# A hybrid state-space, pooling, convolution and feed-forward step on eight cores: modulation weights through eight slots, and four chunks of them moved behind the last weighing

## The chip, the cores and the metric

The kernel runs on all 8 cores of one Trainium2 chip. Each core computes its own 128 latent and 16 context tokens and sends nothing to the others. The metric is device time in microseconds (us) of the slowest core; lower is better.

## What is computed

One layer (DEPTH = 1, model width 1024) of a diffusion backbone over 1024 latent and 128 context tokens, in fp32:

```python
mod = silu(cond) @ ada_w + ada_b              # 1024 -> 6*1024: sh1, sc1, g1, sh2, sc2, g2
h = rmsnorm(x, norm1_g) * (1 + sc1) + sh1
z = h @ w_in                                  # 1024 -> 1280, split in three
y_ssm  = S5 scan, both directions (32 groups, 64 complex states each), gelu, GLU
y_pool = centred windows 2/4/8/16, linear, scale
y_conv = GLU, depthwise conv of 31 taps, LayerNorm, swish
x = x + g1 * (concat(y_ssm, y_pool, y_conv) @ w_out)
h2 = rmsnorm(x, norm2_g) * (1 + sc2) + sh2
x = x + g2 * ((silu(h2 @ w1) * (h2 @ w3)) @ w2)    # d_ff = 2816
y = rmsnorm(x, final_g)
```

Latents and context have different conditioning vectors, so every modulation has two columns. The latent scan starts from cached states. A core needs the state that enters its block, which depends on all other blocks of 128 latents, so it also projects and weighs the 7 "far" blocks.

## The kernel before

All engine programs are straight lines written out by hand, tied by semaphores. The order of the calls in a block is the order in which that engine (or SyncE's DMA queue, SP) works; a wait holds up all that stands behind it.

**Weights.** All weight matrices are one stream of chunks of 128 x 2048 fp32 (1 MB). SyncE issues them into slots of a ring. `SLOT[i]` says which slot chunk i takes; `chunk(i)` first waits until the last chunk of that slot was used (`used`), then issues the load. Slots 0 to 3 have memory of their own. Slots 4 to 7 lie over the tile `lam` (powers of the state eigenvalues), which is written after the first modulation is read out and is read for the last time by the last `weigh`; before the change they serve for the feed-forward weights alone. The stream in order: 8 chunks `ada1` (sh1, sc1), 5 of w_in, 16 of `ada2` (g1, sh2 in the first eight; sc2, g2 in the other eight), 1 of the GLU, 4 of w_out, then the feed-forward.

**Start.** SyncE issues parameters, constants, the near tokens `xW` and the chunks; slots 0 to 3 fill, and chunk 4 waits for `ada_used` 1, and so on. TensorE sums the squares of the near tokens (line 516), then runs `ada` over the 8 chunks (line 497, 8 records a chunk in the trace, of 4 calls: each fp32 matmul is recorded as two), then `mod_turn(0)` (line 509). ScalarE copies the row (`mod_row`, line 953). VectorE computes `powers` meanwhile (lines 1265 and 1266) and then `modulation(0)` (line 1284), after which both engines scale `xW` and TensorE starts w_in (line 572).

**Far blocks.** For far block i, SyncE loads tokens (`far_in(i)`, line 328, double buffer `xf`; waits until block i-2 was projected), VectorE adds positions (`positions(i)`, lines 1297, 1299), ScalarE squares, TensorE sums them, projects (`z_far(i)`, line 614), VectorE forms `uf` (`far_values`, line 1360), ScalarE scales it (`sides`), TensorE weighs it with `lam` (`weigh(i)`, line 631), VectorE multiplies with input rows (`products(i)`, line 1370; the rows are loaded in three groups by `rows_in(g)`, line 334, and group 2 waits until `products(3)` is done), TensorE sums (`gather(i)`, lines 644 to 648; `gather_turn(i)`, line 655), ScalarE reads out (`keep_rows`, `end_sides`) and VectorE takes a `far_step` (lines 1377 to 1381). The TensorE loop over i = 2..6 is `far_mean(i)`, `z_far(i)`, `gather(i-2)`, the squares of i+1, `gather_turn(i-2)`, `weigh(i-1)`, then chunks 2i and 2i+1 of `ada2`. At i = 5 it has `lag_kernels(3)` (lines 678 to 686) behind `z_far(5)`, which needs the last `output_weights(7)` (lines 1329 to 1334) of VectorE, and these stand behind `positions(6)` in VectorE's order. VectorE's own scan over the near block (`scan`, lines 1394 to 1396) is spread between the far steps.

**Lag matrices.** The four `lag_kernels` results go to DRAM (`lags_out`, on ScalarE's queue) and come back as `toep` in 16 transfers (`toeplitz`, line 347, 512-byte pieces) once all four are out. SyncE's order there: 8 of them, `ada2` chunks 12 and 13, 8 more, `xres` (two transfers, after `z_far(6)`), chunks 14 and 15, GLU, the first of w_out, the output states, two more of w_out, four of the feed-forward, and so on.

**Behind the last block.** TensorE: `gather(5)`, `weigh(6)`, `outputs_of_inputs(0)` and (2) (line 712, wait for all of `toep`), `gather(6)`, `outputs_of_inputs(1)`, `gather_turn(6)`, `ada` of chunks 14 and 15, `outputs_of_states(0)` to (2) (line 724, wait for VectorE's `entered`, line 1520), `mod_turn(2)`, `outputs_of_inputs(3)` (after ScalarE has read the banks of 0), `outputs_of_states(3)`, then w_out (line 840), GLU (line 854), w_out, and the feed-forward (lines 890, 903, 914). ScalarE: `mod_row(2)`, then four gelus (line 1168). VectorE: four transposes of y, and behind the second of them `modulation(2)`, which gives sc2 and g2; the GLU matmuls wait for it.

Of the kernel before, what the change touches and what calls it, by code (L numbers as in the profile page):

```python
# [25 lines left out]
FAR = NCORES - 1  # L26
# [93 lines left out]

SLOT = [i % RING for i in range(N_ADA1)] + [0, 1, 0, 2, 3] + [(1 + i) % 2 for i in range(N_ADA2)] + [2, 3, 1, 0, 2]
SLOT += [4, 5, 6, 7, 3, 1, 0, 2] * (-(-(NCHUNK - AT_FFN) // FRING))
# [15 lines left out]
def build(nc, A, O):  # L138
# [170 lines left out]
    def _(sp):  # L309
# [68 lines left out]
        for i in range(3, FAR):  # L378
            far_in(i)
            chunks(ada2 + 2 * i - 2, ada2 + 2 * i - 1)  # L380
            if i == 5:
                rows_in(2)
        toeplitz(0, CH // 2)
# [98 lines left out]
    def _(pe):  # L482
# [311 lines left out]
        for i in range(2, FAR):  # L794
            far_mean(i)
            z_far(i)
            if i == 5:
                lag_kernels(3)
            gather(i - 2)
            if i + 1 < FAR:  # L800
                far_squares(i + 1)
            gather_turn(i - 2)
            weigh(i - 1)
            if i == 2:
                pe.wait_ge(sem("dev_sq"), 2)
                channel_mean(lnq, "conv_var")
            if i == 4:
                for n in range(3):
                    lag_kernels(n)
            if i == 5:  # L810
                mod_turn(1, 4)
            ada(ada2 + 2 * i)
            ada(ada2 + 2 * i + 1)
        gather(FAR - 2)
        gather_turn(FAR - 2)
        weigh(FAR - 1)
        pe.wait_ge(sem("toep_in"), 256)
        outputs_of_inputs(0)
# [4 lines left out]
        gather_turn(FAR - 1)  # L823
        ada(ada2 + 14)
        ada(ada2 + 15)
        outputs_of_states(0)
        outputs_of_states(1)
        outputs_of_states(2)
        mod_turn(2, 6)
        pe.wait_ge(sem("y_rows"), 2)  # L830
        outputs_of_inputs(3)
        outputs_of_states(3)

# [106 lines left out]
    def _(act):  # L940
# [222 lines left out]
        table_for(ACT.Gelu_apprx_tanh)  # L1163
        mod_row(2)
        for m in range(4):
            act.wait_ge(sem("y_done"), m + 1)
            for par in range(2):
# [36 lines left out]
    def _(dve):  # L1204
# [318 lines left out]
        for m in range(4):  # L1523
# [4 lines left out]
            nc.vector.tensor_reduce(view(yT, m * CH * 32 + BL, [[32, CH], [1, OCTX // CH]]), picks[m][:, :, :, :], mybir.AxisListType.X, ALU.add).then_inc(sem("yT_made"), 1)  # L1528
            if m == 1:
                modulation(2, 6)  # L1530
# [228 lines left out]
```

## Time and profile before

| | |
|---|---|
| median of 3 runs | 439.96 us (442.4, 422.24, 439.96) |
| the profiled execution, its own time | 422.87 us |
| its span, slowest core (core 2) | 421.3 us; 1.6 us lie around it |
| spans of the eight cores | 409.0 to 421.3 us |
| TensorE matmul busy | 360.4 us, 86% |
| weight load | 280.3 us, 67% |
| VectorE | 223.6 us, 53% |
| ScalarE | 111.5 us, 26% |
| DMA | 84.36 MB, mean 200 GB/s |

All rows are of one profiled execution. Times in rows are us from the start of the span of that core. A row of a timeline has start, length, engine, line, operation, tiles written and read, count, and in square brackets the idle time of the engine before it with what ended it ("<-DMA ring<-in_weights": a chunk that landed). "issue" is idle time for which the profile shows nothing waited for. Consecutive instructions of one kind are merged in a row. The profiled execution ran within 1 us of the fastest of the three runs; the other two took 17 to 20 us more.

### The profile page before, as it was taken

The numbers are of one execution on the slowest core, as the hardware profiler recorded it, in microseconds if no ns is written. First come the engines' busy times: TensorE is split into PE (matmuls) and PEld (weight loads), VectorE is DVE, ScalarE is ACT, GpSimd is POOL, SyncE is SP. The second block draws the span as 40 slices with busy tenths as digits, with TensorE's granted clock in tenths as the row PEclk, the third lists the DMA queues.
The fourth block names the chain that finished last, engine by engine and source line by source line (L and its number), as shares of the span: only waits on it lengthen the run. The fifth ranks groups of instructions, "written<-read, shape, count | busy, mean of one in ns | idle before, by whom it ended". The sixth has DMA issues, their size and how long they took to land.

```text
span 421.3 us, 9015 instructions; the slowest of 8 cores (409.0 to 421.3 us)
## 1 busy us (share of the span) xinstructions
PE 360.4 (86%) x3458; PEld 280.3 (67%) x3458; DVE 223.6 (53%) x481; ACT 111.5 (26%) x254; POOL 38.2 (9%) x52
## 2 busy tenths in 40 slices
PE   0374899887999999996996766999999999999994
PEld 0220498863648445463542445999999999999993
DVE  1779599999898998845677673223200000000015
ACT  3330455548435223221213232312100000000014
POOL 0200038350000000000000200242000000000000
PEclk9995699999999999998898968999999999999998
DMA  7959997141250534536499999787788888884001
GB/s 200 327 181 285 301 343 298 55 97 37 82 221 2 212 123 169 201 97 239 59 209 143 221 320 387 252 300 247 252 282 259 267 279 260 257 299 188 2 0 56
DMA packets 24218, 84.36 MB, mean 200 GB/s; under 512 B 7280, under 2 KB 13424, under 8 KB 15472
## 3 DMA queue, kind: packets, MB, share of 16 engines
q1 hardware_dynamic: 23024, 82.77, 63.5%
q10 hardware_dynamic: 1152, 1.02, 0.7%
q8 instruction: 28, 0.46, 0.4%
q14 instruction: 14, 0.11, 0.1%
HBM read 82.14 MB, written 1.64 MB: 199 GB/s over the span
## 4 chain that ended last, share of the span: by engine, by line
PE 69%; DMA 12%; SPq 7%; DVE 4%; issue 3%; ACT 3%; POOL 1%; DVEq 0%; ACTq 0%; POOLq 0%
PE banks L903 17%; PE banks L914 9%; PE banks L614 8%; DMA ring<-in_weights 6%; SPq L347 4%; PE banks L840 4%; PE banks L572 4%; PE banks L890 4%; PE banks L584 3%; PE banks L497 3%; DMA xW<-in_x 3%; PE banks L631 3%; DMA xf<-in_x 2%; PE banks L701 2%; PE banks L516 2%
## 5 line engine op out<-in xcount | busy, mean ns | idle before, releaser
L903 PE MATMUL banks<-h,ring 128*128 128x144 f32 x576 | 72.0, 286 | 0.0
L903 PEld LDWEIGHTS banks<-h,ring 128*128 128x128 f32 x576 | 71.2, 190 | 0.0
L1577 DVE TENSOR_TENSOR fT<-gs,banks 128x144 f32<-128x144 f32 x18 | 5.5, 304 | 99.2 <-ACT gs L1194 99.2
L614 PE MATMUL banks<-ring,xf 128*128 128x512 f32 x112 | 49.6, 596 | 0.0
L497 PE MATMUL banks<-ring,condT 128*32 128x512 f32 x192 | 28.8, 710 | 17.5 <-DMA ring<-in_weights 17.5
L914 PE MATMUL banks<-fT,ring 128*128 128x144 f32 x320 | 40.8, 286 | 0.0
L914 PEld LDWEIGHTS banks<-fT,ring 128*128 128x128 f32 x320 | 39.9, 190 | 0.0
L614 PEld LDWEIGHTS banks<-ring,xf 128*128 128x128 f32 x112 | 20.7, 190 | 23.4 <-issue 23.4
L1194 ACT ACTIVATE gs<-banks 128x144 f32<-128x144 f32 x18 | 5.3, 292 | 99.6 <-PE banks L903 99.6
L497 PEld LDWEIGHTS banks<-ring,condT 128*32 128x32 f32 x192 | 5.6, 116 | 32.1 <-issue 31.8
L631 PE MATMUL banks<-lam,u 128*32 128x256 f32 x448 | 25.6, 380 | 0.0
L516 PE MATMUL banks<-sq,ones_d 128*128 128x336 f32 x16 | 7.8, 656 | 17.5 <-ACT sq L1065 17.5
L631 PEld LDWEIGHTS banks<-lam,u 128*32 128x32 f32 x448 | 14.3, 110 | 9.9 <-issue 1.9
L1370 DVE TENSOR_TENSOR prod<-banks,brow 128x1024 f32<-128x1024 f32 x14 | 16.5, 1220 | 6.9 <-PE banks L631 5.7
L572 PE MATMUL banks<-xW,ring 128*128 128x208 f32 x96 | 18.9, 347 | 0.6 <-ACT xW L1073 0.5
L1346 DVE SCALAR_TENSOR_TENSOR cacc<-va,pv,cacc 128x176 f32<-128x176 f32 x60 | 19.1, 397 | 0.0
L572 PEld LDWEIGHTS banks<-xW,ring 128*128 128x128 f32 x96 | 16.7, 192 | 1.9 <-issue 1.8
L516 PEld LDWEIGHTS banks<-sq,ones_d 128*128 128x128 f32 x16 | 3.8, 274 | 20.9 <-issue 20.9
L890 PE MATMUL banks<-xg,ring 128*128 128x146 f32 x128 | 16.3, 287 | 0.0
L890 PEld LDWEIGHTS banks<-xg,ring 128*128 128x128 f32 x128 | 16.1, 189 | 0.0
L584 PE MATMUL banks<-xW,ring 128*128 128x256 f32 x64 | 14.7, 382 | 0.0
L465 POOL TENSOR_TENSOR xres<-xres,kc 128x512 f32<-128x512 f32 x1 | 1.0, 1048 | 146.5 <-DMA xres<-in_x 146.5
(239 smaller groups left out, 546.5 us busy)
## 6 DMA issues: line engine op xcount, KB each, us to landing
ring<-in_weights SPq DMA_DIRECT2D x67, 1024.0 KB, 7.0
xf<-in_x SPq DMA_DIRECT2D x7, 512.0 KB, 5.2
toep<-kb_dram SPq DMA_DIRECT2D x16, 128.0 KB, 10.1
brow<-in_rows SPq DMA_DIRECT2D x3, 512.0 KB, 17.5
xW<-in_x SPq DMA_DIRECT2D x1, 1344.0 KB, 11.5
kc<-in_consts SPq DMA_DIRECT2D x1, 683.0 KB, 6.1
out_tokens<-res SPq DMA_DIRECT2D x2, 288.0 KB, 2.2
braw<-in_bc SPq DMA_DIRECT2D x1, 512.0 KB, 13.9
```

The costliest lines, as they stand in the source:

```text
L347: sp.dma_start(view(toep, par * P, [[2 * P, NPAIR], [1, P]], 16 * s, 16), dview(kb_dram, par * 16 * rk + (CH - 1 - s) * HD, [[rk, 16], [32 ...
L497: last = mm(B[7][32 * q:32 * q + 32, :], condT[:, k, :], ring[SLOT[i]][:, 512 * q:512 * q + 512], start=(k == 0), stop=(k == KT - 1))
L516: mm(B[6][:, 0:NEAR], ones_d[:, :], sq[k % 2][:, 0:NEAR], start=(k == 0), stop=(k == KT - 1)).then_inc(sem("summed"), 1)
L572: last = mm(B[t][:, 0:WIN], w_tile(i, 8 * (t % 2) + k), xW[:, k, 0:WIN], start=(k == 0), stop=(k == KT - 1))
L584: last = mm(B[m % 2][:, 0:2 * P], w_tile(i, 8 * (m % 2) + k), view(xW, k * NEAR + C_OWN, [[WIN - C_OWN, 2], [1, P]]), start=(k == 0), stop ...
L614: last = mm(B[i % 2][:, :], xf[i % 2][:, k, :], w_rows(k), start=(k == 0), stop=(k == KT - 1))
L631: last = mm(bv(2, 256 * pg, [[1, 256]], 32 * j, 32), uf[i % 2][d][:, 32 * q:32 * q + 32], lam[:, d, q, :, :], start=(d == 0), stop=(d == 1))
L840: last = mm(B[O_BANK[m % 4]][:, 0:TOK], w_tile(i, 8 * (m % 2) + k), rhs, start=(k == 4), stop=(k == 3))
L890: last = mm(B[f][:, RAW * e:RAW * e + RAW], w_tile(i, KT * e + k), xg[:, k, :], start=(k == 0), stop=(k == KT - 1))
L903: last = mm(B[f % 4][:, TOK * e:TOK * e + TOK], w_tile(i, KT * e + k), h2[:, k, :], start=(k == 0), stop=(k == KT - 1))
L914: last = mm(B[4 + m // 3][:, TOK * (m % 3):TOK * (m % 3) + TOK], w_tile(i, KT * e + m), fT[f % 4][:, :], start=(f == 0 and m % 3 == 0), st ...
L1346: tapped = STT(cacc[j][:, :], src, w, cacc[j][:, :], ALU.mult, ALU.add)
```

## The change

Four edits. (1) The 8 chunks of `ada1` go round eight slots instead of four; the chunks of w_in behind them then wait for earlier uses of their slots. (2) In SyncE's order, `rows_in(2)` moves from behind chunks 8 and 9 of `ada2` to behind `far_in(6)`. (3) TensorE runs `ada` of chunks 12 and 13 behind `weigh(6)` instead of at the end of i = 6, and 14 and 15 behind `outputs_of_states(2)` instead of ahead of `outputs_of_states(0)`; `mod_turn(2)` moves behind `outputs_of_inputs(3)`. (4) To go with it, ScalarE copies the last row ahead of the fourth gelu instead of ahead of the first, and VectorE takes `modulation(2)` behind the third transpose instead of the second.

```diff
--- before.py
+++ after.py
@@ -118,7 +118,7 @@
 NCHUNK = _n
 RING, FRING = 4, 8
 
-SLOT = [i % RING for i in range(N_ADA1)] + [0, 1, 0, 2, 3] + [(1 + i) % 2 for i in range(N_ADA2)] + [2, 3, 1, 0, 2]
+SLOT = [i % FRING for i in range(N_ADA1)] + [0, 1, 0, 2, 3] + [(1 + i) % 2 for i in range(N_ADA2)] + [2, 3, 1, 0, 2]
 SLOT += [4, 5, 6, 7, 3, 1, 0, 2] * (-(-(NCHUNK - AT_FFN) // FRING))
 W_IN_ORDER = (4, 5, 6, 8, 7, 9, 0, 1, 2, 3)
 
@@ -377,9 +377,9 @@
         chunks(ada2 + 2, ada2 + 3)
         for i in range(3, FAR):
             far_in(i)
+            if i == 6:
+                rows_in(2)
             chunks(ada2 + 2 * i - 2, ada2 + 2 * i - 1)
-            if i == 5:
-                rows_in(2)
         toeplitz(0, CH // 2)
         chunks(ada2 + 12, ada2 + 13)
         toeplitz(CH // 2, CH)
@@ -809,11 +809,14 @@
                     lag_kernels(n)
             if i == 5:
                 mod_turn(1, 4)
-            ada(ada2 + 2 * i)
-            ada(ada2 + 2 * i + 1)
+            if i + 1 < FAR:
+                ada(ada2 + 2 * i)
+                ada(ada2 + 2 * i + 1)
         gather(FAR - 2)
         gather_turn(FAR - 2)
         weigh(FAR - 1)
+        ada(ada2 + 12)
+        ada(ada2 + 13)
         pe.wait_ge(sem("toep_in"), 256)
         outputs_of_inputs(0)
         pe.wait_ge(sem("mod"), 2)
@@ -821,14 +824,14 @@
         gather(FAR - 1)
         outputs_of_inputs(1)
         gather_turn(FAR - 1)
-        ada(ada2 + 14)
-        ada(ada2 + 15)
         outputs_of_states(0)
         outputs_of_states(1)
         outputs_of_states(2)
-        mod_turn(2, 6)
+        ada(ada2 + 14)
+        ada(ada2 + 15)
         pe.wait_ge(sem("y_rows"), 2)
         outputs_of_inputs(3)
+        mod_turn(2, 6)
         outputs_of_states(3)
 
         def out_half(m, ks):
@@ -1161,8 +1164,9 @@
 
 
         table_for(ACT.Gelu_apprx_tanh)
-        mod_row(2)
         for m in range(4):
+            if m == 3:
+                mod_row(2)
             act.wait_ge(sem("y_done"), m + 1)
             for par in range(2):
                 A_(ysb[m][:, :, par, :], bv(2 * (m % 3) + par, 0, [[HD, CH], [1, HD]]), ACT.Gelu_apprx_tanh).then_inc(sem("y_rows"), 1)
@@ -1526,7 +1530,7 @@
             step(TT(picks[m][:, :, :, :], view(yT, m * CH * 32 + BL, [[32, CH], [1, OCTX // CH], [OCTX // CH, NCORES]]),
                     view(kc, K_SEL, [[0, CH], [0, OCTX // CH], [1, NCORES]]), ALU.mult))
             nc.vector.tensor_reduce(view(yT, m * CH * 32 + BL, [[32, CH], [1, OCTX // CH]]), picks[m][:, :, :, :], mybir.AxisListType.X, ALU.add).then_inc(sem("yT_made"), 1)
-            if m == 1:
+            if m == 2:
                 modulation(2, 6)
                 STT(gsc[:, 1, :, :], modc[:, 32:40, :], 1.0, view(pv, V_N2, [[1, KT], [0, 2]]), ALU.add, ALU.mult).then_inc(sem("gsc"), 1)
```

## Rows read from the trace of the kernel before

**Rows 1.** The spans of two cores, with mean granted clock.

```profile
core 2: 421.3 us, clock 0.953
...
core 5: 419.8 us, clock 0.945
```

**Rows 2.** Timeline of TensorE, core 2, 25 to 46 us: the first modulation.

```profile
25.24 3.64 PE L497 MATMUL banks<-ring,condT 128*32 128x512 f32 x32
33.50 1.94 PE L497 MATMUL banks<-ring,condT 128*32 128x512 f32 x8 [4.61 <-DMA ring<-in_weights]
...
43.91 1.93 PE L497 MATMUL banks<-ring,condT 128*32 128x512 f32 x8 [0.63 <-DMA ring<-in_weights]
```

**Rows 3.** Timeline of VectorE, core 2, 41 to 48 us.

```profile
41.02 2.36 DVE L1266 TENSOR_TENSOR pS<-pS,ptmp 128x1024 f32<-128x1024 f32 x2
47.90 0.19 DVE L1284 TENSOR_TENSOR modc<-banks,pv 128x32 f32<-128x32 f32 x1 [4.51 <-PE banks L509]
```

**Rows 4.** The chain that ended last, core 2: start, us, what.

```profile
184.57 0.33 SPq L334
184.99 8.25 DMA xf<-in_x
...
232.63 2.64 SPq L317
```

**Rows 5.** Timeline of VectorE, core 2, at 193 us.

```profile
193.33 0.69 DVE L1297 TENSOR_TENSOR xf<-xf,kc 128x512 f32<-128x512 f32 x1 [8.84 <-DMA xf<-in_x]
```

**Rows 6.** Timeline of TensorE, core 2, 182 to 204 us.

```profile
182.81 0.64 PE L678 MATMUL banks<-wc,bblk 128*32 128x128 f32 x16
...
184.09 0.62 PE L678 MATMUL banks<-wc,bblk 128*32 128x128 f32 x16
...
187.78 7.11 PE L614 MATMUL banks<-ring,xf 128*128 128x512 f32 x16
198.63 1.08 PE L678 MATMUL banks<-wc,bblk 128*32 128x128 f32 x16 [3.73 <-DVE wc L1334]
...
204.08 3.66 PE L631 MATMUL banks<-lam,u 128*32 128x256 f32 x64
```

**Rows 7.** The same, 217 to 239 us.

```profile
217.40 0.64 PE L644 MATMUL banks<-prod,kc 128*32 128x256 f32 x8
...
219.47 3.66 PE L631 MATMUL banks<-lam,u 128*32 128x256 f32 x64
...
227.77 1.92 PE L497 MATMUL banks<-ring,condT 128*32 128x512 f32 x8 [3.78 <-DMA ring<-in_weights]
...
238.85 0.64 PE L644 MATMUL banks<-prod,kc 128*32 128x256 f32 x8 [1.94 <-DVE prod L1370]
```

**Rows 8.** Timeline of VectorE, core 2, 223 to 246 us.

```profile
223.33 2.36 DVE L1370 TENSOR_TENSOR prod<-banks,brow 128x1024 f32<-128x1024 f32 x2 [0.97 <-PE banks L631]
...
234.08 0.23 DVE L1381 TENSOR_TENSOR F<-F,Fe 128x64 f32<-128x64 f32 x1 [0.17 <-DVE F L1379]
...
245.55 0.76 DVE L1520 TENSOR_TENSOR stf<-st,dt 128x256 f32<-128x256 f32 x2
```

**Rows 9.** Timeline of TensorE, core 2, 246 to 260 us.

```profile
246.52 1.93 PE L497 MATMUL banks<-ring,condT 128*32 128x512 f32 x8 [4.02 <-DMA ring<-in_weights]
248.39 4.57 PE L724 MATMUL banks<-wc,stf 64*32 64x128 f32 x192
...
257.62 0.43 PE L712 MATMUL banks<-toep,u 128*32 128x128 f32 x8 [3.72 <-issue]
...
259.54 3.40 PE L840 MATMUL banks<-ymp,ring 128*128 128x144 f32 x16
```

**Rows 10.** Timeline of TensorE, core 5, 199 to 239 us.

```profile
199.05 0.70 PE L678 MATMUL banks<-wc,bblk 128*32 128x128 f32 x16 [3.05 <-DVE wc L1334]
...
229.84 5.51 PE L631 MATMUL banks<-lam,u 128*32 128x256 f32 x64
...
238.18 0.64 PE L644 MATMUL banks<-prod,kc 128*32 128x256 f32 x8 [1.96 <-DVE prod L1370]
```

## The prediction, made before the change was run

> **What bounds the kernel now.** I read the spans of the cores first [rows 1]: core 2 ends last and core 5 is 1.5 us behind it, so a gain counts only as far as both have it. The profiled execution took 422.87 us, the span of core 2 and 1.6 us around it; the lowest of the three runs is 422.24, and their median, 439.96, is 17 us above the profiled one for the same program. All sums below are made against 422.87.
>
> In the chain that ended last TensorE has by far the largest part, and from 50 to 184 us and again from 260 us on TensorE hardly stops. So I looked for its holes, in the timeline of TensorE, and at what ended each. There are three places, and each edit aims at one.
> - First modulation: TensorE waits for chunks 4 to 7, one at a time, and the first of them comes 4.61 us after chunks 0 to 3 are done [rows 2]. SyncE asks for chunk 4 only when chunk 0 is used, and so the loads pause.
> - Far block 6: VectorE sits idle 8.84 us for the last far tokens [rows 5]. The chain shows why: `rows_in(2)` is issued at 184.57, behind the products it waits for, and `xf` only after it, landing 8.25 us later [rows 4]. VectorE's next work feeds `lag_kernels(3)`, and TensorE stands 3.73 us [rows 6].
> - Around the last weighing: 3.78 us for chunk 13 [rows 7], then 4.02 us for chunk 15, right ahead of `outputs_of_states(0)` [rows 9].
>
> **Part 1, eight slots.** TensorE ran chunks 0 to 3 without a wait from 25.24, each 0.9 us, so chunk 3 had landed by 28.0. Chunks 4 to 7 were then taken at a distance of (43.91 - 33.50)/3 = 3.47 us [rows 2], which is the DMA's pace. Without the pause chunk 7 lands between 25.3 + 13.9 = 39.2 and 28.0 + 13.9 = 41.9. From the start of its matmuls to `modulation(0)` it is 47.90 - 43.91 = 4.0 us [rows 2, 3], so the row is ready for VectorE at 43.2 to 45.9. But VectorE works on `powers` until 41.02 + 2.36 = 43.38 [rows 3] and takes `modulation(0)` behind them: what is late next is VectorE, and no ring can give more than its idle 4.51 us. The gain is 4.51 at best and 2.0 at worst; I take 4.2, since chunk 3 most likely landed near the start of TensorE's run. Half of the late matmuls are at the 1.2 GHz clock (1.94 against 0.91 us a chunk) [rows 2]; they stay so, as each chunk is still waited for. The w_in chunks and the tokens behind them move forward with the queue; their issues now wait for uses 1 to 4, all past by 29 us. From there to 184 us TensorE and VectorE both shift as a whole, and the DMA has pauses of its own; I cost this at nothing. If that cover were gone, the most it could take is the 4.2 again.
>
> **Part 2, tokens before rows.** `far_in(6)` then waits only for `z_far(4)`, done near 176 us; a transfer of this size takes 8.25 at most [rows 4], so it is there before VectorE comes at 184.5. `rows_in(2)` passes nothing new: it still waits for the products, and the chunks behind it go out as before. VectorE's 8.84 us are gone; TensorE gets back only the 3.73 us [rows 5, 6], since `z_far(5)` runs until 187.78 + 7.11 = 194.9 anyway. The stop also costs the clock: from `lag_kernels(3)` to `weigh(4)` it is 204.08 - 198.63 = 5.45 us [rows 6], while the same work at full clock is one lag group, 184.09 - 182.81 = 1.28 [rows 6], and gather to weigh, 219.47 - 217.40 = 2.07 [rows 7], 3.35 together. So `weigh(4)` moves by 3.73 + 2.1 = 5.8 us on core 2. On core 5 the stop is 3.05 [rows 10], and with 1.3 for its clock I take 4.4. Bounds: 3.0 (the hole alone, core 5) and 5.8.
>
> **Part 3, the four chunks.** All after part 2, on core 2, times as if part 1 gave nothing. `weigh(5)` starts at 213.7 and ends at 217.3. Chunk 12 and the wait for 13 no longer stand there, but `gather(5)` needs `products(5)`, which start when the weighing ends and take 2.36 [rows 8]: TensorE idles 2.5 us instead of 3.78. `gather(5)` at 219.9, `weigh(6)` from 222.9 to 226.5 at full clock (3.66) [rows 7], 228.4 at half (5.51, as core 5 has it) [rows 10]. Then VectorE is late: from the start of `products(5)` to the end of the far step ahead of `products(6)` it is 234.31 - 223.33 = 10.98 [rows 8], all its own work, so `products(6)` can't start before 217.5 + 11.0 = 228.5 and ends at 230.9. Before, VectorE waited for the weighing there. TensorE meanwhile pays for chunks 12 and 13 (landed by then), 1.9 us at full clock and 3.8 at half [rows 2], then `outputs_of_inputs(0)` and (2), about 1.1. `gather(6)` comes at 231.4 to 233.3; I take 232.3, against 238.85 [rows 7]: 6.5 us earlier. `outputs_of_inputs(0)` also needs all of `toep`. That train of transfers begins when the last lag matrix is out, so it moves by at least the 3.7 us of part 2; I cost it at nothing, and at up to 2 us if it doesn't move.
>
> From `gather(6)` to the first half of `entered` it is 245.55 + 0.76 - 238.85 = 7.5 us [rows 7, 8], so `outputs_of_states(0)` can start at 239.8 instead of behind chunk 15 at 248.39 [rows 9]. Three of them take 4.6. Then chunks 14 and 15 (1.9). SyncE may issue them only after the moved chunks 12 and 13 are used, near 229; before, it came to chunk 14 only at 232.63, behind `toep` and `xres` [rows 4], though chunk 12 had long been used, so they and GLU and w_out behind them aren't later, and are there when TensorE comes at 244.4. If they were late, each us would be paid in full. Then `outputs_of_inputs(3)` 0.7, `mod_turn(2)` 1.0 with the wait for ScalarE's copy, `outputs_of_states(3)` 1.6. That makes 249.6 against 259.54 [rows 9], but for one thing: TensorE stood 3.72 us inside `outputs_of_inputs(3)` for nothing that a semaphore explains [rows 9]. I read it as instructions that had not arrived, after 400 small ones in 5 us. The two chunks now lie in between and hide up to 1.9 of it; bounds 1.8 and 3.7, and I take 2.8. So w_out starts at 252.4, a gain of 7.1 for parts 2 and 3. `modulation(2)` one transpose later on VectorE costs under 1 us in idle time there, and GLU has w_out work ahead of it.
>
> The Trainium skill (Runtime: NRT & Kernel Launch, Instruction fetch mechanics) says that crossing an instruction block is mostly hidden, since the next page is fetched while the current one runs. The row speaks against it: 3.72 us in the open [rows 9]. By that rule the sum would have no term of 2.8.
>
> On core 5 the same steps give less: `weigh(4)` 4.4 earlier, VectorE's floor then 5 us below the 238.18 of its `gather(6)` [rows 10], and there chunk 15 wasn't what `outputs_of_states(0)` waited for, so the 2 us that core 2 gets from the order of chunk 15 are missing. I take 5.2 at `gather(6)`, less 1.9 for the two chunks that now lie behind the states and plus 0.5 to 0.9 of the stall hidden: 4.0.
>
> **Sum.** Core 2: 421.3 - 4.2 - 7.1 = 410.0. Core 5: 419.8 - 4.2 - 4.0 = 411.6, which now sets the end. The feed-forward behind is TensorE's own pace, and moves as a whole. With 1.6 around it: 413.2 us, 2.3% below 422.87.
>
> **Rivals.**
> - Moved waits (0.22): the far part is bound by VectorE's 10.98 us and by half clock (weigh 5.5, chunks 3.8). For it: core 5 has both already. Against: part 2 takes away the stop that drops the clock. Then parts 2 and 3 give 2 on core 5: 415.2 and up to 417.
> - Eight slots give little (0.12): all eight cores now load without a pause, and the pace falls, so that chunk 7 still lands near 43 us. For it: the pace was 3.47 us with pauses [rows 2]. Gain 0 to 1: 416.5. The Trainium skill (HBM Reference, Specifications (TRN2)) gives a core some 358 GB/s when both of a pair stream; by that a chunk would take 2.9 us as an estimate, and chunk 7 would be early. The row has 3.47.
> - The unexplained stall is hidden (0.14): an order with more work between the small matmuls lets the instructions arrive. Gain 2.8 more: 410.4.
> - Slower (0.04): SyncE's queue. Chunks 14, 15, GLU and w_out all stand behind the wait for chunks 12 and 13, now used behind `weigh(6)` on TensorE. If chunk 15 landed more than 9 us later than now (246.5, where TensorE took it [rows 9]), TensorE would stop ahead of `outputs_of_inputs(3)` and then for each chunk of w_out. It decides from 256 us on; at 265 us it would cost 18 and give 431. Against: the queue frees as fast as before.
>
> **How the numbers follow.** My case has 0.48: 413, own range 410 to 416. About 2% is what a measurement can tell from no change here, 8.5 us, so the border is 414.4. Over 2% faster: two thirds of my case, all of the hidden stall, a little of the others, 0.55. Slower 0.04; the rest, 0.41, within. The range goes from 408, the hidden stall with 2 us more. Two of the three runs before stood 17 to 20 us above the profiled one; a median that falls there gives 439.96 - 9.7 = 430. I take that in: 408 to 431.
>
> **What would show it.** The idle ahead of `modulation(0)` under 0.5 us, with chunk 7 there by 42; no idle of VectorE ahead of `positions(6)` and none of TensorE ahead of line 678; `products(6)` without a wait for TensorE; `outputs_of_states(0)` behind `entered`, not behind a chunk; chunk 15 landed before TensorE asks. It is wrong if one of these stays, if TensorE waits for `toep`, or if the stall of 3.7 us grows.

## The result, and the profile after

The change is slower: 444.49 us median (441.88 to 445.54, 4 runs) against 431.1 us for the kernel before in the same session (419.4 to 442.4, 4 runs). The ratio is 1.056, 95% interval 1.041 to 1.072; it leaves out the two slow runs of before (439.96 and 442.4 us), and so sets the change against 419.4 and 422.24. The profiled execution took 444.35 us against 422.87, so 21.5 us more where 9.7 less was predicted.

The first view is that of the cores, of the changed kernel: span and mean granted clock of each.

```profile
core 1: 442.8 us, clock 0.889
core 2: 438.0 us, clock 0.896
...
core 7: 435.8 us, clock 0.895
```

All eight have a mean clock of 0.88 to 0.90, where core 2 of before had 0.953 [rows 1]. The line of the page with the granted clock in 40 slices tells where; first before, then after.

```profile
PEclk9995699999999999998898968999999999999998
```

```profile
PEclk9995899888888888888887869979999999999998
```

Before, the digits fall only in the first modulation, between 190 and 270 us and in the last slice. After, an unbroken row of 8 begins in the eighth slice. In stretches of 30 us (columns: stretch, its length, busy time of TensorE with matmul records, mean granted clock, DMA share, GB/s), core 2 of before:

```profile
80.00:110.00 30.00, 25.15 (x158) 1.00 0.26 63
...
140.00:170.00 30.00, 29.57 (x285) 1.00 0.49 177
```

and core 1 of after:

```profile
80.00:110.00 30.00, 26.20 (x124) 0.80 0.25 58
110.00:140.00 30.00, 29.15 (x388) 0.81 0.37 107
140.00:170.00 30.00, 29.87 (x196) 0.81 0.51 155
170.00:200.00 30.00, 29.74 (x421) 0.81 0.38 115
...
260.00:290.00 30.00, 26.20 (x428) 0.89 0.80 247
```

TensorE is as busy as before and does less. On all eight cores the clock is at 0.81 of its upper level from 83 or 84 us to about 240, on five of them with 3 to 4 us at the lower level in between. It isn't the lower level of 1.2 GHz, which I had priced, but a third one between the two. The projections of the far blocks show the price; their group on the page before and after (busy us, mean ns of one):

```profile
L614 PE MATMUL banks<-ring,xf 128*128 128x512 f32 x112 | 49.6, 596 | 0.0
```

```profile
L614 PE MATMUL banks<-ring,xf 128*128 128x512 f32 x112 | 60.5, 703 | 0.0
```

That is 10.9 us in this one group. One call of 16 records takes 7.11 us at full clock [rows 6] and 8.67 at 0.81 (202.21 below).

What the edits were meant to do is there all the same. In the timeline of TensorE, core 1 of after:

```profile
24.38 3.64 PE L497 MATMUL banks<-ring,condT 128*32 128x512 f32 x32
29.74 1.06 PE L497 MATMUL banks<-ring,condT 128*32 128x512 f32 x8 [1.72 <-DMA ring<-in_weights]
...
39.33 1.94 PE L497 MATMUL banks<-ring,condT 128*32 128x512 f32 x8 [1.58 <-DMA ring<-in_weights]
...
202.21 8.67 PE L614 MATMUL banks<-ring,xf 128*128 128x512 f32 x16
210.81 0.73 PE L678 MATMUL banks<-wc,bblk 128*32 128x128 f32 x16
...
240.23 0.74 PE L644 MATMUL banks<-prod,kc 128*32 128x256 f32 x8 [2.81 <-DVE prod L1374]
...
253.12 1.08 PE L644 MATMUL banks<-prod,kc 128*32 128x256 f32 x8 [2.67 <-DVE prod L1374]
...
262.02 5.04 PE L724 MATMUL banks<-wc,stf 64*32 64x128 f32 x192 [5.59 <-DVE stf L1524]
266.99 1.92 PE L497 MATMUL banks<-ring,condT 128*32 128x512 f32 x16
268.73 0.62 PE L712 MATMUL banks<-toep,u 128*32 128x128 f32 x16
...
271.65 2.23 PE L843 MATMUL banks<-ymp,ring 128*128 128x144 f32 x16
...
296.66 2.26 PE L843 MATMUL banks<-ymp,ring 128*128 128x144 f32 x8 [7.67 <-DMA ring<-in_weights]
...
303.31 2.22 PE L893 MATMUL banks<-xg,ring 128*128 128x146 f32 x16
```

and of its VectorE:

```profile
40.16 2.36 DVE L1270 TENSOR_TENSOR pS<-pS,ptmp 128x1024 f32<-128x1024 f32 x2
43.32 0.19 DVE L1288 TENSOR_TENSOR modc<-banks,pv 128x32 f32<-128x32 f32 x1 [0.79 <-PE banks L509]
...
198.02 0.68 DVE L1301 TENSOR_TENSOR xf<-xf,kc 128x512 f32<-128x512 f32 x1
```

The last chunk of the first modulation is taken at 39.33 instead of 43.91 [rows 2], the modulation stands at 43.32 instead of 47.90 [rows 3], VectorE waits for no far tokens at 198.02 [rows 5], the stop ahead of the last lag matrix is gone (210.81), both chunks behind the states are there when TensorE asks, and the 16 matmuls of line 712 run in one piece, without the 3.72 us [rows 9]. The 5.59 us ahead of line 724 are the wait for `entered` that the prediction had there. One wait it did not have: 7.67 us for a chunk in the middle of w_out. The chain that ended last, core 1, has it as a transfer (start, us, what):

```profile
277.87 18.65 DMA ring<-in_weights
296.66 2.26 PE banks L843 x8
```

So there are two findings to explain, the clock and the chunk. For the clock one more row counts. Line 584 projects the near tokens, in four calls. The third of them starts on cores 2 and 3 of after at 79.23 and 78.66 us, each counted from the core's own start:

```profile
79.23 3.72 PE L584 MATMUL banks<-xW,ring 128*128 128x256 f32 x16
...
78.66 3.72 PE L584 MATMUL banks<-xW,ring 128*128 128x256 f32 x16
```

and on the same two cores of before 3.5 us apart:

```profile
83.69 3.72 PE L584 MATMUL banks<-xW,ring 128*128 128x256 f32 x16
...
80.21 3.72 PE L584 MATMUL banks<-xW,ring 128*128 128x256 f32 x16
```

### The profile page after: what moved, and what is told of

The parts are those of the page before. It is cut to its first block, busy times and chain, and to the rows that moved or that the text cites. A ratio compares the mean times of both kernels' runs of the same rounds, so it can differ in the third digit from the quotient of the medians.

```text
span 442.8 us, 9011 instructions; the slowest of 8 cores (435.8 to 442.8 us)
## 1 busy us (share of the span) xinstructions
PE 382.9 (86%) x3458; PEld 290.9 (66%) x3458; DVE 223.7 (51%) x481; ACT 111.9 (25%) x254; POOL 38.3 (9%) x52
## 4 chain that ended last, share of the span: by engine, by line
PE 78%; DMA 11%; DVE 4%; issue 2%; ACT 2%; SPq 1%; DVEq 0%; ACTq 0%
PE banks L906 16%; PE banks L614 13%; DMA ring<-in_weights 11%; PE banks L917 9%; PE banks L631 6%; PE banks L572 4%; PE banks L497 4%; PE banks L584 4%; PE banks L893 4%; PE banks L701 2%; PE banks L562 2%; PE banks L843 2%; PE banks L549 1%; PE banks L724 1%; DVE prod L1374 1%
## 5 line engine op out<-in xcount | busy, mean ns | idle before, releaser
L614 PE MATMUL banks<-ring,xf 128*128 128x512 f32 x112 | 60.5, 703 | 0.0
L614 PEld LDWEIGHTS banks<-ring,xf 128*128 128x128 f32 x112 | 24.3, 223 | 29.7 <-issue 29.7
L497 PE MATMUL banks<-ring,condT 128*32 128x512 f32 x192 | 27.3, 687 | 7.2 <-DMA ring<-in_weights 7.2
L631 PE MATMUL banks<-lam,u 128*32 128x256 f32 x448 | 31.8, 447 | 0.0
L631 PEld LDWEIGHTS banks<-lam,u 128*32 128x32 f32 x448 | 15.6, 126 | 14.5 <-issue 4.0
L1364 DVE SCALAR_TENSOR_TENSOR u<-banks,rt,zshift 128x512 f32<-128x512 f32 x7 | 5.3, 750 | 25.3 <-PE banks L614 25.3
L584 PE MATMUL banks<-xW,ring 128*128 128x256 f32 x64 | 16.7, 420 | 0.0
L843 PE MATMUL banks<-ymp,ring 128*128 128x144 f32 x64 | 10.0, 310 | 7.7 <-DMA ring<-in_weights 7.7
```

Of the source, the lines that this page charges most:

```text
L497: last = mm(B[7][32 * q:32 * q + 32, :], condT[:, k, :], ring[SLOT[i]][:, 512 * q:512 * q + 512], start=(k == 0), stop=(k == KT - 1))
L584: last = mm(B[m % 2][:, 0:2 * P], w_tile(i, 8 * (m % 2) + k), view(xW, k * NEAR + C_OWN, [[WIN - C_OWN, 2], [1, P]]), start=(k == 0), stop ...
L614: last = mm(B[i % 2][:, :], xf[i % 2][:, k, :], w_rows(k), start=(k == 0), stop=(k == KT - 1))
L631: last = mm(bv(2, 256 * pg, [[1, 256]], 32 * j, 32), uf[i % 2][d][:, 32 * q:32 * q + 32], lam[:, d, q, :, :], start=(d == 0), stop=(d == 1))
L843: last = mm(B[O_BANK[m % 4]][:, 0:TOK], w_tile(i, 8 * (m % 2) + k), rhs, start=(k == 4), stop=(k == 3))
```

## The experiments

**How they are read.** 0.81 always came to both cores of a pair (0 and 1, 2 and 3, and so on), and wherever it came it began on both within about 1 us, each counted from its own start. So the starts of a pair lie close together, and times read on its two cores can be compared to about 1 us. I call a pair low where both its cores have a mean clock under 0.925; a core at full clock has 0.94 to 0.97. Before, a core at full clock ended near 414 us, the later of a pair near 417 and an execution without a low pair at 419 to 424; a low core ended at 433 to 440, and so one low pair sets the time. Of the change itself the clocks of five executions are on record: 13 of 20 pairs were low. The sessions ran on several chips, and each has its own runs of before; sessions are told by the chip's behaviour. First come the edits alone.

**The eight slots alone.**

```diff
-SLOT = [i % RING for i in range(N_ADA1)] + [0, 1, 0, 2, 3] + [(1 + i) % 2 for i in range(N_ADA2)] + [2, 3, 1, 0, 2]
+SLOT = [i % FRING for i in range(N_ADA1)] + [0, 1, 0, 2, 3] + [(1 + i) % 2 for i in range(N_ADA2)] + [2, 3, 1, 0, 2]
```

> Only edit 1 (the eight chunks of the first modulation go round eight slots); all else as before. Theory A (the loss comes from the clock, and edit 1 brings it on, by letting all eight cores begin their dense matmuls without the pauses of the start): granted clock 0.81 from about 83 us on in nearly every execution, on at least one pair of cores, and a time of 437 to 443 us. Theory B (the clock falls by chance, as often with the kernel before, whatever the edits): some executions near 418, some near 440, as before. Theory C (edits 2 to 4 bring the clock down or cost the time by themselves): about 418, 4 us under the kernel before. In cores that keep the full clock the first modulation is taken 4 us earlier and the core ends 4 us earlier.

438.25 us (434.44 to 439.1, 7 runs), ratio 1.043 (1.036 to 1.050). 12 of 28 pairs were low, in every execution one at least; of the kernel before, on the same chip, 19 of 92, in 13 of 23 executions. At full clock this edit gives almost nothing: the later core of a full-clock pair ends at 416.8 us against 417.0.

**The far tokens alone.**

```diff
         for i in range(3, FAR):
             far_in(i)
+            if i == 6:
+                rows_in(2)
             chunks(ada2 + 2 * i - 2, ada2 + 2 * i - 1)
-            if i == 5:
-                rows_in(2)
```

> Only edit 2 (the last far tokens are asked for ahead of the input rows). Theory A: the clock is as with the kernel before; where it is full, core 2's stop of 3.7 us ahead of the last lag kernels is gone and the slowest core ends 2 to 4 us earlier: 417 to 420 us against 420 to 422. Theory B: the same. Theory C: the clock falls to 0.81 in nearly every execution, about 440.

430.29 us (415.86 to 440.23, 12 runs), ratio 0.991 (0.985 to 0.997). 10 of 48 pairs low, as before; the later core of a full-clock pair ends at 414.3 against 417.0. This edit is a gain, clear of noise, if a small one.

**The four chunks alone (edits 3 and 4), and all but the slots (edits 2 to 4).**

```diff
+        ada(ada2 + 12)
+        ada(ada2 + 13)
         pe.wait_ge(sem("toep_in"), 256)
...
-        mod_turn(2, 6)
+        ada(ada2 + 14)
+        ada(ada2 + 15)
         pe.wait_ge(sem("y_rows"), 2)
```

> Only edits 3 and 4 (the last four modulation chunks later on TensorE, with the ScalarE and VectorE steps that go with them). Theory A: the clock is as with the kernel before; with the full clock the time is 420 to 426: the wait for chunk 15 ahead of the states is gone (up to 3 us), and TensorE waits instead for the last w_out chunk (5 to 8 us), since SyncE can ask for the w_out and feed-forward chunks only behind the modulation chunks. Theory C: the clock falls, or the w_out wait alone makes it clearly slower than before.

> The changed kernel with the first modulation back on four slots. Theory A: the clock is as with the kernel before, in part of the executions 0.81 and in part full; with full clock 416 to 420. Theory B: the same share of low clock as before and as with the change. Theory C: low clock in nearly every execution, about 444, as with the whole change.

The chunks alone: 445.25 us (7 runs), ratio 1.012 (1.005 to 1.018), 5 of 28 pairs low; the later core of a full-clock pair 421.9, so 4.9 worse than before. All but the slots: 442.84 us (14 runs), ratio 1.006 (1.002 to 1.010), 10 of 56 pairs low, 418.6. The low clock is no more frequent than before in either: of the four edits it is the slots that bring it on more often. And what the chunks cost is there without the slots: in the profiled execution of the chunks alone TensorE waits 2.8 to 6.1 us in w_out on each of the eight cores, in that of the slots alone on none.

**A later start in step.** In the first ten profiled executions (before, after and the kernels up to the two with w_out's slots, below) the distance of a pair at the third far block (line 614) is under 2.0 us in 18 pairs, of which 16 are low, and over 2.0 in 22, of which none is. The border was set after seeing them: the farthest low pair stands at 1.96, the next pairs above it, at full clock, at 2.21. With four slots one core of a pair leads by 2.2 to 5.0 us in before; with eight, the last chunk is there about when VectorE's powers end, and the two go on closer together. To part "in step" from "earlier" and "eight slots", VectorE of the kernel before does three multiplications more, whose result nothing uses:

```diff
         dve.sem_inc(sem("powers_all"), 1)
+        for _ in range(3):
+            step(TT(view(ptmp, 0, [[1, 2048]]), view(pS, 0, [[1, 2048]]), view(pS, 0, [[1, 2048]]), ALU.mult))
         modulation(0, 5)
```

> The kernel before, four slots and its own orders, with three extra VectorE multiplications (2.3 us each, results unused) ahead of the first modulation step, so that every core begins w_in near 52 us, held by VectorE and not by its DMA. Theory S (in step: the clock of a pair of cores is lowered to 0.81 near the last w_in matmuls when its two cores run there within about 0.6 us of each other): the cores of a pair now start within 0 to 1.5 us of each other instead of 3, so the low clock comes in about as many pairs as with the eight slots (12 of 28), in nearly every execution, and the median is near 443. In the profiled execution the low pairs are those within 0.6 us. Theory E (early: it comes because the dense matmuls start earlier and with fewer pauses): no more often than with the kernel before (19 of 92 pairs), since they start 2 to 6 us later; executions without it at 424 to 427.

441.9 us (441.19 to 444.78, 6 runs), ratio 1.050 (1.046 to 1.054). 22 of 24 pairs low, 9 of 44 of before beside it, though w_in starts at 51.3 to 52.4 us, later than on any core before, and four slots are used. So neither an earlier start nor eight slots are needed for the low clock. It came at 149 us here and not at 83, as the page line shows (slices of 11 us):

```profile
PEclk9995699989999988888888756888999999999997
```

**Eight slots, half of the chunks asked for last.**

```diff
-        chunks(*range(AT_WIN + 1))
+        chunks(*range(AT_ADA1 + 6))
...
+        chunks(*range(AT_ADA1 + 6, AT_WIN + 2))
```

> Eight slots as in edit 1, but the last two chunks of the first modulation and the first of w_in are asked for behind 1.5 MB that is needed later (the b matrices and the first two blocks of far tokens). Nothing waits for a slot; the DMA, not VectorE, is last again. Theory S: if the cores of a pair end up more than 1 us apart at w_in, the low clock comes in no more pairs than before (one in five); if they stay within 0.6 us, it comes as with the eight slots. Theory E: as often as before, because w_in starts no earlier than before (46 to 50 us). Theory Q (it is the deep queue of loads at the start that draws the current): as often as with the eight slots, wherever the cores stand to each other.

437.18 us (6 runs), ratio 1.044 (1.034 to 1.053), 18 of 24 pairs low. The pairs stayed 0.4 to 1.8 us apart, so this didn't tell the two causes apart.

**w_out's last three chunks in slots of their own**, asked for ahead of the feed-forward's: on edits 2 to 4, and on the whole change.

```diff
-SLOT = [i % RING for i in range(N_ADA1)] + [0, 1, 0, 2, 3] + [(1 + i) % 2 for i in range(N_ADA2)] + [2, 3, 1, 0, 2]
-SLOT += [4, 5, 6, 7, 3, 1, 0, 2] * (-(-(NCHUNK - AT_FFN) // FRING))
+SLOT = [i % RING for i in range(N_ADA1)] + [0, 1, 0, 2, 3] + [(1 + i) % 2 for i in range(N_ADA2)] + [2, 3, 4, 5, 6]
+SLOT += [7, 1, 0, 3, 2, 4, 5, 6] * (-(-(NCHUNK - AT_FFN) // FRING))
...
-            if SLOT[i] >= RING and AT_FFN <= i < AT_FFN + FRING:
+            if SLOT[i] >= RING and i > AT_GLU and not [j for j in before if j > AT_GLU]:
...
-        chunks(AT_OUT + 1, AT_OUT + 2, *range(AT_FFN, AT_FFN + FRING - RING), AT_OUT + 3, *range(AT_FFN + FRING - RING, NCHUNK))
+        chunks(AT_OUT + 1, AT_OUT + 2, AT_OUT + 3, *range(AT_FFN, NCHUNK))
```

> Edits 2 to 4 with four slots at the start, and the last three w_out chunks in slots 4 to 6 (free from the last weighing on), asked for ahead of the feed-forward chunks. If the wait for the fourth w_out chunk (7.7 us on the slowest core after the change) comes from its slot and its place in the queue, it is gone, and with full clock the time is 413 to 416, 5 to 8 us under the 421 to 425 of the same edits without this. If the DMA is simply too far behind, TensorE waits as long at the first feed-forward chunk and the time stays at 421 to 425.

> The whole change, with the w_out chunks in slots 4 to 6 as in the run before. The low clock comes as often as with the change (theory S: the cores of a pair are still within 1 us), in nearly every execution; the w_out wait is gone, so 434 to 438 instead of 444. Pairs that keep the full clock end at 408 to 411.

On edits 2 to 4: 434.34 us (415.84 to 477.54, 7 runs), 9 of 28 pairs low; later core of a full-clock pair 412.3 us, 6.3 less than without these slots (418.6). On the whole change: 433.62 us (431.08 to 472.61, 7 runs), 22 of 28 pairs low; 410.6 against 416.5. The wait in w_out is gone (core 6, at full clock, from its first matmul of w_out to the first of the feed-forward):

```profile
245.21 2.23 PE L843 MATMUL banks<-ymp,ring 128*128 128x144 f32 x16
...
267.05 2.23 PE L893 MATMUL banks<-xg,ring 128*128 128x146 f32 x16
```

**Four kernels on a chip of another kind.** The next four were to repeat the three unused multiplications behind the scaling, where they delay VectorE and hold no pair in step, and to look for the best version: far tokens and w_out's slots; the same with chunks 14 and 15 moved; edits 2 to 4 with w_out's slots once more.

```diff
         modulation(0, 5)
...
             last.then_inc(sem("hW_more"), 1)
+        for _ in range(3):
+            step(TT(view(ptmp, 0, [[1, 2048]]), view(pS, 0, [[1, 2048]]), view(pS, 0, [[1, 2048]]), ALU.mult))
```

> The same three extra VectorE multiplications on the kernel before as in e5, but placed behind the first modulation step and the scaling of the near tokens. They delay both cores of a pair alike and hold neither for the other. Theory S: the cores of a pair stay about 3 us apart in most pairs, and the low clock comes in about one pair in five, as with the kernel before; executions without it at 422 to 429. If the three multiplications themselves, or a later start, bring the low clock on, it comes in nearly every pair, as in e5 (22 of 24).

> Edit 2 alone, with the last three w_out chunks in slots 4 to 6. Four slots at the start, modulation chunks where they were. The low clock as with the kernel before, one pair in five. With full clock 415 to 418, like edit 2 alone (416 to 418): nothing waits for w_out there, so its slots give 0 to 1 us.

> Edit 2, only chunks 14 and 15 moved on TensorE (12 and 13 stay at the end of i = 6), w_out chunks in slots 4 to 6. With full clock 413 to 418. If moving 12 and 13 too was worth something (the wait of TensorE for chunk 13), it is 1 to 3 us above the e7 kernel on the same chip; if VectorE's work sets that stretch anyway, the two are equal.

> The kernel of e7 once more, on the chip of the three runs beside it: with full clock 415 to 417, about 5 us below the kernel before; low clock in one pair in five to one in three; in executions with a low pair 433 to 436, against 436 to 440 with the kernel before.

Here no kernel, before included (444.29 us, 11 runs), had an execution at full clock. 0.81 came in bursts, of some 15 us on cores 0 to 3 and of 4 to 11 us on cores 4 to 7, and also in the feed-forward, in pairs 3 to 4 us apart too. So the delay (449.06 us) could decide nothing. The three others had 438.38 (the profiled execution 431.12), 439.69 and 439.52 us, each some 5 us under before; no ratio with an interval came out.

**Only the odd cores held, or whole pairs.** What stood against the theory was that it was a correlation. So the whole change got a branch on a column of the constants, ahead of the first modulation. It adds two unused multiplications on the odd cores, which puts pairs apart; the control adds them on cores 2, 3, 6 and 7.

```diff
+        odd = dve.value_load(kc[0:1, K_ODD:K_ODD + 1].bitcast(mybir.dt.int32))
+        with dve.If(odd != 0):
+            for k in range(2):
+                TT(view(ptmp, 0, [[1, 2048]]), view(pS, 0, [[1, 2048]]), view(pS, 0, [[1, 2048]]), ALU.mult).then_inc(sem("apart"), 1)
+                dve.wait_ge(sem("apart"), k + 1)
...
+    out[:, K_ODD] = core % 2
```

The control differs in one line:

```diff
-    out[:, K_ODD] = core % 2
+    out[:, K_ODD] = core // 2 % 2
```

> The whole change, and ahead of the first modulation the VectorE of cores 1, 3, 5 and 7 alone runs two more multiplications of 2048 elements (2.29 us each in the run with three of them; their result is used by nothing), behind a branch on a column of the constants. That puts the two cores of each pair some 3 to 6 us apart, as most pairs of the kernel before are; everything else, the eight slots and the closer work behind them, stays. In-step theory: the clock is at full speed on most pairs (at most 5 of 20 low, where the change alone had 13 of 20), so the median falls from 444.5 to about 419 to 422 us: 413.7, the mean of the change's full-clock cores, and 4.6 for the held cores, and the slowest of four such. Rival, the change's denser work itself lowers the clock: as many pairs low as before, 444 to 449 us.

> The same program, but the branch is taken on cores 2, 3, 6 and 7: as many cores are held for as long, and the two cores of each pair stay in step. In-step theory: over half of the pairs low, 441 to 447 us. Rival, what counts is how many cores of the chip work at once: as good as the kernel with the odd cores held, 419 to 422 us. Rival, the held work or the branch itself changes the clock: both kernels alike, at whatever they show.

> The whole change, w_out's last three chunks in slots 4 to 6 and asked for ahead of the feed-forward's, and the odd cores held by two multiplications. In-step theory: most pairs at full clock; the change with these slots had 409.0 us on its full-clock cores and 410.6 on the later of a pair, so 413 to 416 us, against some 436 for the kernel before. Rival, dense work lowers the clock: 431 to 436 us.

> The far tokens ahead of the input rows, and w_out's last three chunks in slots 4 to 6 asked for ahead of the feed-forward's; four slots for the first modulation as before, nothing held. It ran on the chip with the short bursts only. In-step theory: about a fifth of the pairs low, as before; executions without a low pair 410 to 413 us (before 419 to 424), with one 431 to 435 (before 436 to 440); ratio to before about 0.98. Rival, the slots of w_out's chunks matter only where the chunks behind are late: nothing gained beyond the far tokens' 0.991.

It was the chip with the bursts again (before 442.24 us, 438.24 to 447.29). Odd cores held: 440.01 us (437.54 to 440.65, 4 runs), 10 of 16 pairs low. Whole pairs held: 448.23 us (444.58 to 450.28, 6 runs), 24 of 24 low. The same work differs by 8.2 us. The page lines of both show where, the slices from 110 to 200 us:

```profile
PEclk9996599999999999999989788688888888889898
```

```profile
PEclk9985599989988889889988698688888988898998
```

With the odd cores held and w_out's slots: 436.08 us; far tokens and w_out's slots, nothing held: 438.65. My 419 to 422 and 413 to 416 us were missed, since the bursts of the feed-forward come here in any case.

> The change with the odd cores held by two multiplications, once more. On the chip with the short bursts it took 440.0 us, and three of its four pairs kept the full clock up to 255 us. In-step theory: on a chip without bursts at most one pair in four low and 419 to 422 us for executions without a low pair; on the one with bursts 437 to 441 us again. Rival, the change's denser work lowers the clock: 441 to 449 us on any chip.

> The same program with the holds given to cores 2, 3, 6 and 7, so that pairs stay in step. It took 448.2 us on the chip with the bursts, all four pairs low from 63 to 144 us on. In-step theory: over half of the pairs low on any chip, 441 to 450 us, and 8 us or more above the kernel with the odd cores held. Rival, the difference of 8 us between the two was chance: the two agree within 3 us.

This time it was a chip without bursts (before 420.89 us, 418.92 to 425.2, 13 runs, none of 52 pairs low). Odd cores held: **423.42 us** (422.15 to 429.96, 10 runs), none of 40 pairs low, ratio to before 1.0065 (1.0035 to 1.0096). Whole pairs held: **448.0 us** (429.25 to 448.58, 5 runs), a low pair in 4 of 5 executions, 5 of 20 pairs. The third call of the near projection (line 585 here) on cores 2 and 3, with the odd cores held:

```profile
81.06 3.72 PE L585 MATMUL banks<-xW,ring 128*128 128x256 f32 x16
...
86.06 3.72 PE L585 MATMUL banks<-xW,ring 128*128 128x256 f32 x16
```

and with whole pairs held:

```profile
84.63 3.72 PE L585 MATMUL banks<-xW,ring 128*128 128x256 f32 x16
...
85.36 3.72 PE L585 MATMUL banks<-xW,ring 128*128 128x256 f32 x16
```

The second kernel's cores, in its profiled execution; pair 0 is low:

```profile
core 0: 436.9 us, clock 0.895
core 1: 435.4 us, clock 0.894
core 2: 417.4 us, clock 0.953
```

Core 0 keeps its full clock until 244 us and has 0.81 from there to 404, in its page line from the slice at 240 us on:

```profile
PEclk9996799989999999999986887788888888888998
```

The two kernels have the same instructions and hold four cores for the same time; only which cores differ. A low pair came in 4 of 5 executions with pairs in step and in none of 10 with pairs apart; the change's dense work alone doesn't bring the low clock. Four of the five low pairs are held ones (cores 2 and 3, 6 and 7), so starting early isn't what counts either. But less than expected came: 5 of 20 pairs, not over half, and in the profiled execution three pairs in step kept their clock, and the fourth kept it past the whole first dense stretch. Being in step allows it and doesn't force it. Over twelve profiled executions without bursts, pairs within 2.0 us were low in 17 of 22, pairs farther apart in 0 of 26.

## Why the prediction was wrong

**What it would have been at full clock.** In the kernel with the odd cores held the even cores run the whole change with nothing added to their work but the branch. Core 6, TensorE:

```profile
236.29 5.38 PE L725 MATMUL banks<-wc,stf 64*32 64x128 f32 x192 [5.95 <-DVE stf L1532]
...
246.58 2.23 PE L844 MATMUL banks<-ymp,ring 128*128 128x144 f32 x16
...
267.05 2.26 PE L844 MATMUL banks<-ymp,ring 128*128 128x144 f32 x8 [3.13 <-DMA ring<-in_weights]
...
274.68 2.22 PE L894 MATMUL banks<-xg,ring 128*128 128x146 f32 x16
```

The prediction had w_out start at 252.4 - 4.2 = 248.2 on core 2. Here it starts at 246.58 on core 6 and at 246.8 on core 2, where before had 255.5 and 259.54 [rows 9]. Up to there the sum held for these two cores, and a little more came. But both were the later of their pair before. Core 4, the earlier of its pair, had w_out at 249.5 already and has it at 249.3 here: the prediction summed on two late cores and doesn't have this case. The 40 even cores of that kernel's executions end at 413.6 us in the mean, where 410.0 to 411.6 was predicted; before had 413.5 on the same cores, early and late ones mixed. And the full-clock pairs of the change itself end, by their later core, at 416.5 against 417.0 before on another chip. So at full clock the whole change is worth about half a microsecond, as far as two chips can be compared.

**Part 1, the eight slots: the step that failed is "I cost this at nothing".** The term itself came where it was read: `modulation(0)` on core 2 starts at 43.44 instead of 47.90 us, 4.5 earlier for 4.2 predicted (on core 3, the earlier of the pair, 1.9). Little of it reaches the end: the later core of a full-clock pair gains 0.2 us by the slots alone (416.8 against 417.0), and 1.7 beside the other edits and w_out's slots (410.6 against 412.3). Where the rest goes wasn't followed. Then "TensorE and VectorE both shift as a whole ... I cost this at nothing". That failed. The gain lies mainly on the later core of each pair: before, core 3's projection ran 3.5 us ahead of core 2's. The edit takes most of the distance away, both cores of the pair work in step, and in 13 of 20 pairs the clock falls to 0.81. The later core of a low pair of the change ends at 441.6 us in the mean, the later of its full-clock pairs at 416.5: 25.1 us. I had priced the clock at 1.0 and at its lower level only. The spans of the eight cores, 409.0 to 421.3 us, stood in the table of before, but I never set the two cores of one pair side by side, nor asked why the median of before was 17 us above its profiled execution; I only let it widen the range. The runs of before have that same clock, in 13 of 23 executions on one chip.

**Part 2, the far tokens: right in the wait, a little high in the size.** The stop is gone, and alone the edit gives 2.7 us on the later of a pair (414.3 against 417.0), ratio 0.991. That is just under the 3.0 to 5.8 of the prediction.

**Part 3, the four chunks: here the step that failed is "so they and GLU and w_out behind them aren't later".** For chunks 14, 15 and the GLU it holds. But three chunks of w_out and four of the feed-forward stand behind them in SyncE's queue, and the fourth of w_out behind all. From the first matmul of w_out to the first of the feed-forward it takes 274.68 - 246.58 = 28.1 us here, and 267.05 - 245.21 = 21.8 with w_out's slots moved. On core 2 of before it was 23.0:

```profile
282.55 2.23 PE L890 MATMUL banks<-xg,ring 128*128 128x146 f32 x16
```

So 28.1 - 23.0 = 5.1 us of the gain are given back there, 3.13 as a wait and the rest as matmuls at half clock behind it. On core 1 of after, which is past its 0.81 by then, it is 303.31 - 271.65 = 31.7, with 7.67 us of wait. The runs show the same term: edits 3 and 4 alone cost 4.9 us net of what they gain ahead of w_out, and moving the slots gives 6.3 and 5.9 (the kernels with and without them ran on different chips, each at full clock).

**Instructions.** The stall of 3.72 us isn't there in after, in whole; 2.8 was taken, 3.7 was the bound. That the two chunks in between hide it isn't shown: with edits 2 to 4 and w_out's slots TensorE's order is the same, and a gap of 1.9 to 3.0 us stands in line 712 on each core (2.1 to 4.5 in before). On core 4 with the odd cores held a gap of 1.78 us without a cause stands in line 725 instead. The Trainium skill's rule of the prediction, a crossing mostly hidden (Runtime: NRT & Kernel Launch, Instruction fetch mechanics), agrees with core 1 of after at this place, if these gaps are instructions that had not arrived, which no run shows; the row of before disagrees.

**The rivals.** The slower one was about SyncE's queue, right in place ("for each chunk of w_out") and wrong in price and point: it was to decide from 256 us, with chunk 15 late. Chunk 15 wasn't late, and the fourth chunk of w_out was. By itself it makes no kernel slower than before by over 2%. None of the four names this clock.

**Together**, from 413.2: + 5.9 for w_out (416.5 against 410.6) + 25.1 for the clock = 444.2, measured 444.35 in the profiled execution. That they meet so closely is partly luck: these terms are means, partly from different chips, and the slowest of eight cores lies above its mean, while part 1 gave less than its 4.2.

## What to carry to other kernels

Before an edit that evens out the start of the cores, set the two cores of each pair side by side, at the beginning of the dense stretch and in the granted clock: here the step from over 2 us between them to under 2 came with a price of 25 us for each pair whose clock fell. A median far above the profiled execution is a rival to be priced, not noise to widen a range with. When chunks move back in a queue in order, follow every later chunk to the first whose user doesn't move with it, not only the ones that were moved.

## What the runs showed of the hardware

- A third clock between the two: 0.81 of full speed, from 83 to about 240 us in after, worth 703 against 596 ns for the mean fp32 matmul record of the far projections. The Trainium skill has this state (TensorE: Matmul & The Clock Gate, Part 1: The HAM clock gate): 13/16 of full speed, for a whole die, once three of its cores run dense matmuls. The size agrees, 0.81. The reach and the condition don't: here all four cores of a die work densely in every execution, and 0.81 comes to pairs, often to one of four (core 0 and 1 above at 0.895, core 2 at 0.953), or to none, in all 13 executions of before on one chip.
- On the chips without bursts it lasted some 160 us, whenever it began: 83 to 243 us with the slots alone (core 6), 149 to 309 with VectorE held (core 0), 244 to 404 with whole pairs held (core 1). It ended there with TensorE at work: with VectorE held, core 2 is busy for 32.00 of the 32 us from 308 to 340, at 1.00. What it cost the later core of a pair lies between 15 us (VectorE held, 439.5 against 424.5) and 25 (the whole change).
- In step within 2 us: 17 of 22 pairs low; farther apart: 0 of 26; with the odd cores held on purpose 0 of 40, against 5 of 20 with whole pairs held. Why the distance matters, and what decides among pairs in step, isn't shown.
- Chips differ. On one, 0.81 came in bursts of 4 to 15 us whatever the distance, and no kernel, before included, ran under 431 us there. What makes that chip different is open.
- The best version on a chip without bursts wasn't settled. Shown faster than before is the far tokens' edit alone, 0.991; with w_out's slots added (edits 2 to 4) single executions reach 415.84 us, and the median, 434.34, is set by low pairs. The odd cores held together with w_out's slots ran only on the chip with bursts.
